# Two of the eight channel blocks of a depthwise convolution computed by GpSimd instead of VectorE

### What does this kernel compute?

```python
def causal_dwconv(x, w, b):                       # w: (taps, channels)
    k = w.shape[0]
    y = lax.conv_general_dilated(x, w[:, None, :].astype(x.dtype), (1,), [(k - 1, 0)],
                                 dimension_numbers=('NWC', 'WIO', 'NWC'),
                                 feature_group_count=x.shape[-1])
    return y + b

# second_block
qk = jax.nn.silu(causal_dwconv(jnp.concatenate([aq, ak], axis=-1), mlstm_conv_w[l], mlstm_conv_b[l]))   # 4 taps
...                                                               # branch a: mLSTM, y_a
u = causal_dwconv(ba * jax.nn.sigmoid(bb), conf_dw_w[l], conf_dw_b[l])                                  # 31 taps
y_b = jax.nn.silu(layernorm(u, conf_ln_g[l], conf_ln_b[l])) * jax.nn.silu(bz)
...                                                               # branch c, the gated sum of the three, w_out
```

### What does the change do?

`Conv` takes a number of blocks for VectorE, here 6. Blocks 6 and 7 go to a new function `pool`, called in GpSimd's program of the second block after the loads of the mLSTM branch and before those of the third branch. GpSimd has two instructions per step where VectorE has one: a TENSOR_SCALAR into a buffer `tap` and a TENSOR_TENSOR that adds it to `acc`, the latter after the semaphore of the former; each of the two blocks has its own buffer. VectorE's portions stay where they are and run out after 186 steps. TensorE's channel sum waits for GpSimd's semaphore at blocks 6 and 7.

```diff
--- before.py
+++ after.py
@@ -2256,16 +2256,46 @@
 class Conv:
 
 
-    def __init__(self, c, name, src, dst, taps, w_of, bias_of=None, made=None):
+    def __init__(self, c, name, src, dst, taps, w_of, bias_of=None, made=None, blocks=KT):
 
         self.c, self.src, self.dst, self.taps, self.w_of, self.bias_of, self.made = c, src, dst, taps, w_of, bias_of, made
-        self.done = c.span(name, KT)
+        self.blocks = blocks
+        self.done = c.span(name, blocks)
         self.pos, self.last = 0, {}
+        if blocks < KT:
+            self.steps, self.pool_done = c.span(name + "_step", (KT - blocks) * (taps - 1)), c.span(name + "_pool", KT - blocks)
+            self.tmp, self.weighed = [c.room("tap", [P, S]) for _ in range(2)], c.span(name + "_tap", (KT - blocks) * (taps - 1))
+
+    def end_of(self, j):
+        return self.done.at(j) if j < self.blocks else self.pool_done.at(j - self.blocks)
+
+    def pool(self, G):
+
+        n = m = 0
+        for j in range(self.blocks, KT, 2):
+            for i in range(self.taps):
+                for both in range(2):
+                    x, out, w = self.src[:, j + both, i:i + S], self.dst[:, j + both, :], self.w_of(i, j + both)
+                    if i == 0:
+                        G.wait_ge(*self.made(j + both))
+                        ins = G.tensor_scalar(out, x, w, self.bias_of(j + both), ALU.mult, ALU.add)
+                    else:
+                        tmp = self.tmp[both][:, :]
+                        G.tensor_scalar(tmp, x, w, None, ALU.mult).then_inc(self.weighed.sem, 1)
+                        m += 1
+                        G.wait_ge(*self.weighed.at(m - 1))
+                        G.wait_ge(*self.steps.at(n - 2))
+                        ins = G.tensor_tensor(out, out, tmp, ALU.add)
+                    if i == self.taps - 1:
+                        ins.then_inc(self.pool_done.sem, 1)
+                    else:
+                        ins.then_inc(self.steps.sem, 1)
+                        n += 1
 
     def dve(self, V, n):
 
         v = self.c.v
-        for self.pos in range(self.pos, min(self.pos + n, KT * self.taps)):
+        for self.pos in range(self.pos, min(self.pos + n, self.blocks * self.taps)):
             both, k = divmod(self.pos, 2 * self.taps)
             i, j = k // 2, 2 * both + k % 2
             x, out, w = self.src[:, j, i:i + S], self.dst[:, j, :], self.w_of(i, j)
@@ -2280,7 +2310,7 @@
                 V.scalar_tensor_tensor(out, x, w, out, ALU.mult,
                                        ALU.add).then_inc(*((self.done.sem, 1) if i == self.taps - 1 else v.tick()))
             self.last[j] = v.last()
-        self.pos = min(self.pos + 1, KT * self.taps) if n else self.pos
+        self.pos = min(self.pos + 1, self.blocks * self.taps) if n else self.pos
 
 
 class GateInto:
@@ -2340,7 +2370,7 @@
         self.gate = GateInto(c, ACT.Sigmoid, col(c, "bin_bb", 0, 8), self.pad[:, :, self.LEAD:self.LEAD + S], ready)
         self.padded = c.span("cleared", 1)
         self.conv = Conv(c, "conf_conv_done", self.pad, self.acc, self.TAPS, lambda i, j: col(c, "dww", 8 * i + j),
-                         lambda j: col(c, "dwb", j), self.gate.gated.at)
+                         lambda j: col(c, "dwb", j), self.gate.gated.at, blocks=6)
 
     def pe(self, T):
         self.p_ba.pe(T)
@@ -2717,7 +2747,7 @@
         self.p_bz.pe(T)
         T.wait_ge(*self.before[0])
         for j in range(KT):
-            T.wait_ge(*self.start.conv.done.at(j))
+            T.wait_ge(*self.start.conv.end_of(j))
             ins = T.matmul(c.ps[0][:, 0:S], c.ones[:, :], acc[:, j, :], start=j == 0, stop=j == KT - 1)
         ins.then_inc(self.summed.sem, 1)
         T.wait_ge(*self.before[1])
@@ -3059,6 +3089,7 @@
 
     def pool(self, G):
         self.mlstm.pool(G)
+        self.start.conv.pool(G)
         self.nsa.pool(G)
         self.r_norm.pool(G)
```

### What does the profiler show before the change?

The page is one execution under the profiler, slowest core; times in us unless marked ns, Lnnn a source line. Parts: engine busy times, 40 slices in busy tenths (PEclk is TensorE's granted clock), DMA queues, the critical chain, the costliest instruction groups (busy, mean ns, idle before and its releaser), DMA issues.

```text
span 3532.3 us, 60956 instructions
## 1 busy us (share of the span) xinstructions
PE 3284.6 (93%) x19496; PEld 2874.1 (81%) x19496; DVE 2376.5 (67%) x4958; ACT 1881.8 (53%) x3434; POOL 301.4 (9%) x386
## 2 busy tenths in 40 slices
PE   7899999999879999969999979999889999879999
PEld 6789887999779788869888867888769888768887
DVE  3656565665998434674888897666645888896665
ACT  3554355444535335524666685545545666784554
POOL 0200020000000000000333300000001333200000
PEclk9999999999989999999999999999989999999999
DMA  5245543555424552524555504555425555405554
GB/s 204 72 143 185 184 159 116 194 185 177 149 78 162 186 185 80 177 72 164 187 184 185 186 22 137 192 194 191 150 74 184 185 184 185 147 0 200 193 192 152
DMA packets 149255, 547.13 MB, mean 155 GB/s; under 512 B 16650, under 2 KB 16698, under 8 KB 148608
## 3 DMA queue, kind: packets, MB, share of 16 engines
q1 hardware_dynamic: 143136, 521.21, 44.2%
q0 software_dynamic: 5984, 24.08, 1.9%
HBM read 542.01 MB, written 3.20 MB: 154 GB/s over the span
## 4 chain that ended last, share of the span: by engine, by line
PE 60%; issue 19%; DVE 13%; POOL 4%; ACT 4%; POOLq 0%; DVEq 0%; DMA 0%; ACTq 0%
PE bank L542 17%; PE bank L544 17%; PE bank L543 17%; POOL parts L3750 4%; DVE second_hot L4016 2%; PE bank L1251 2%; DVE ring_low L474 2%; DVE first_hot L4011 1%; PE bank L2208 1%; DVE acc L2280 1%; PE bank L2850 1%; PE bank L624 1%; DVE H L4023 1%; PE bank L1399 1%; ACT ring_high L468 1%
## 5 line engine op out<-in xcount | busy, mean ns | idle before, releaser
L474 DVE TENSOR_TENSOR ring_low<-ring,ring_high 128x1024 fp32r<-128x1024 f32 x943 | 1144.2, 1222 | 522.7 <-ACT ring_high L468 519.0
L468 ACT ACTIVATE ring_high<-ring 128x1024 fp32r<-128x1024 f32 x943 | 980.9, 1050 | 107.4 <-PE bank L544 104.8
L3785 PE MATMUL bank<-h_feat,ring_high 128*128 128x512 f32 x2048 | 723.9, 399 | 0.0
L542 PE MATMUL bank<-h_feat,ring_high 128*128 128x256 f32 x1984 | 573.0, 289 | 20.9 <-DVE ring_low L474 16.3
L3786 PE MATMUL bank<-h_feat,ring_low 128*128 128x256 f32 x2048 | 575.2, 281 | 0.0
L543 PE MATMUL bank<-h_feat,ring_low 128*128 128x256 f32 x1984 | 566.8, 286 | 0.0
L544 PE MATMUL bank<-h_feat,ring_high 128*128 128x256 f32 x1984 | 566.6, 286 | 0.0
L542 PE MATMUL bank<-ring_low,hid_high 128*128 128x512 f32 x1280 | 500.4, 391 | 6.0 <-DVE hid_low L4047 4.4
L544 PE MATMUL bank<-ring_high,hid_high 128*128 128x512 f32 x1280 | 500.6, 391 | 0.0
L543 PE MATMUL bank<-ring_high,hid_low 128*128 128x512 f32 x1280 | 500.3, 391 | 0.0
L3785 PEld LDWEIGHTS bank<-h_feat,ring_high 128*128 128x128 f32 x2048 | 384.8, 188 | 95.9
(11 more groups left out here) (554 smaller groups left out, 4278.7 us busy)
## 6 DMA issues: line engine op xcount, KB each, us to landing
ring<-stream SPq DMA_DIRECT2D x994, 512.0 KB, 3.3
row<-rows POOLq DMA_DIRECT2D x15, 512.0 KB, 5.4
bias_c<-bias_by_distance POOLq DMA_DIRECT2D x1, 3072.0 KB, 19.6
x_kept<-x_tok POOLq DMA_DIRECT2D x2, 1024.0 KB, 5.9
x_tok<-x_kept POOLq DMA_DIRECT2D x2, 1024.0 KB, 6.1
bias_a<-bias_by_distance POOLq DMA_DIRECT2D x1, 1536.0 KB, 13.1
x_tok<-x POOLq DMA_DIRECT2D x1, 1024.0 KB, 5.4
mem<-mem POOLq DMA_DIRECT2D x1, 1024.0 KB, 9.8
```

What stands on the lines that cost most here:

```text
L468: A.activation(self.high[:, g % HIGH, :], self.ring[:, g % RING, :], ACT.Copy).then_inc(self.rounded, 1)
L474: V.tensor_tensor(self.low[:, g % RING, :], self.ring[:, g % RING, :], self.high[:, g % HIGH, :].bitcast(F32), ALU.subtract).then_inc(self ...
L542: T.matmul(out, lh, rl, start=start, stop=False, **kw)
L3785: T.matmul(out[:, :], wh[:, at], c.ht_both[:, :, n, :], start=n == 0, stop=False, skip_group_check=True)
```

### How fast was the old version?

| | |
|---|---|
| time, median of 3 runs | 3527.14 us (3523.99 to 3532.95) |
| profiled execution, its own time / its span | 3534.15 us / 3532.3 us |
| TensorE busy | 3284.6 us (93%) |
| VectorE busy | 2376.5 us (67%) |
| ScalarE busy | 1881.8 us (53%) |
| GpSimd busy | 301.4 us (9%), 386 instructions |
| chain that ended last, by engine | PE 60%, issue 19%, DVE 13%, POOL 4%, ACT 4% |
| the 240 fused steps of the long convolution (L2280, `acc`) | first start 881.1 us, last start 1114.5 us, median 476 ns each |

### Faster or slower?

Slower: a run takes 0.66% more time than it did.

The changed kernel took 3551.64 us (median of 5 runs, 3550.89 to 3560.12) against 3532.95 us before (5 runs). The ratio of the means is 1.0066 (3554.2 to 3530.7 us), 95% interval 1.0048 to 1.0085: slower by about 23 us.

The account below looks back on a forecast made before the run. VectorE, nearly saturated, was taken to pace the stretch of GpSimd's work. Stretch of 54 to 72 us, less some 12 us idle and 1 us gained, left about 50 us: 3577 us predicted, range 3540 to 3602.

Parts of the forecast that it names:

- The steps that VectorE loses are its last 62, in a stretch where TensorE is full, so their 25 us gain only 1 us.: From 1070.83 us on, TensorE is busy without a gap; only two first products ahead of a tile split gain about 1 us.
- VectorE's fused step stands for GpSimd as its plain addition was seen to do.: Where GpSimd works beside VectorE, the fused step should wait about 0.6 us when a GpSimd instruction got there first.
- The next line always takes 0.41 us, with GpSimd idle.: VectorE line after the additions that take 1.01 or 0.41 us; its constant 0.41 us was read as running beside idle GpSimd.
- 120 instructions at 0.45 to 0.6 us stretch VectorE by 54 to 72 us.: GpSimd's instructions for blocks 6 and 7, from before 881 us; 0.45 us was a guess for products; 54 to 72 us.
- VectorE's idle time takes up 12 us.: VectorE idles 2.1 us in 25 over GpSimd's estimated 130 to 150 us, absorbing some 12 us of the stretch.
- GpSimd works for 130 to 150 us and ends well before the channel sum.: GpSimd's work on blocks 6 and 7, estimated at 130 to 150 us, ends near 1030 us, before TensorE's channel sum.
- about 50 had been forecast: Net loss where VectorE paces the kernel: the stretch less idle time and the first us gained, about 50 us remaining.

### Why was the prediction right in direction and too high in size?

The main cause: while GpSimd reads its operands, VectorE's instructions with two operands in the same memory are held up, and GpSimd's 120 products and sums lay beside the stretch in which VectorE paces the kernel. That work run as a mere extra, with nothing taken from VectorE, cost 29 us (ratio 1.0083, 1.0067 to 1.0100); memsets in its place cost nothing (ratio 0.9994, 0.9981 to 1.0007). Memsets neither read nor compute, so the runs do not part the one from the other; that a VectorE instruction which takes one operand from TensorE's result memory kept its 0.68 us beside the same GpSimd work points to the reading. What the change took off VectorE was worth at most some 2.4 us.

- *The steps that VectorE loses are its last 62, in a stretch where TensorE is full, so their 25 us gain only 1 us.* Right. With GpSimd's steps left out VectorE's busy time fell by 22.7 us and the kernel's ratio was 0.9991 (0.9981 to 1.0001); the channel sum came 2.4 us sooner. Why 2.4 and not 1 was not followed up.
- *VectorE's fused step stands for GpSimd as its plain addition was seen to do.* Right. It had been seen for TENSOR_TENSOR only, where one line took up to 1.01 us beside a GpSimd addition and 0.41 at the least; the fused step behind a GpSimd sum took 0.96 us instead of 0.47, the tile split 1.75 instead of 1.22. The Trainium skill, page "SBUF — State Buffer", section "Who interferes with whom", says that a VectorE instruction with two SBUF inputs contends with a GpSimd instruction that reads SBUF, not with one that only writes it. By that rule the memsets should leave the fused steps alone, and the trace agrees: five of them took 2.06 us beside memsets, as with an idle GpSimd.
- *The next line always takes 0.41 us, with GpSimd idle.* This reading of the trace of before was wrong. A GpSimd addition was issued into that line, after VectorE had begun, and there the addition was the longer one, 0.93 us where the one before it took 0.74:

```profile
1902.16 0.74 DVE L3970 TENSOR_TENSOR pick<-pick,idx_f 128x256 f32<-128x256 f32 x2
1902.58 0.93 POOL L3750 TENSOR_TENSOR parts<-parts 128x256 f32<-128x256 f32 x1 [2.09 <-ACT parts L3853]
```

So the trace already held a case in which GpSimd gave way. The estimate that follows counts all 120 of its instructions as holding VectorE.

- *120 instructions at 0.45 to 0.6 us stretch VectorE by 54 to 72 us.* This is the term that was mis-sized: the stretch was 37.0 us, or 0.31 us per instruction. The sum costs 0.49 us (29.1 us for 60 sums alone), near the 0.6 that the trace of before showed. The product costs 0.18 us (10.5 us for 60 products alone), and its 0.45 was a guess that no row carried; its span in the trace, mostly 1.1 us where the sum's is 0.7, does not tell how long VectorE stands. Why it costs less than a sum stays open.
- *VectorE's idle time takes up 12 us.* Two thirds of that: between the last gating of the convolution's input and VectorE's first normalization statistics of the mLSTM branch, 12 us after GpSimd's last sum, VectorE was busy 37.5 us longer, its idle time fell from 12.6 to 4.3 us, and 29.2 us came through.
- *GpSimd works for 130 to 150 us and ends well before the channel sum.* Right: it worked from 870 to 1019.6 us, and the channel sum began at 1156.8. No wait for GpSimd arose. The 149.5 us came out with some luck, since 18.15 of them went to a single sum that no row foretold (last section).

So 37.5 - 8.3 - 2.7 leaves 26.5 us at the channel sum, where about 50 had been forecast; the last 2.7 us are what was made good between the statistics and the channel sum. With the steps left out that part was as short (125.0 us, 124.9 in the changed kernel, 127.6 before), but it was 126.0 us also with all steps kept and GpSimd's work as an extra, so only a part of it comes from the steps that VectorE was spared. The measured ratio of 1.0066 is about 23 us. The forecast's own terms give 41 to 59 us; the measured time fell into the range because the range reached down to 3540, further than these terms do. With the product at its true price the forecast of 54 to 72 us of stretch would have been 40 (60 x 0.49 + 60 x 0.18).

### What carries over to other kernels?

GpSimd is not a free second VectorE: before moving elementwise work to it, look in the trace for a two-operand VectorE line whose duration has two values, and check whether a GpSimd instruction ran beside the longer one; each moved instruction can then cost VectorE that difference. Here a moved step saved VectorE less than 0.4 us, and the sum that GpSimd made of it cost VectorE 0.49 us, its product another 0.18. Ask also where the relieved engine's instructions disappear: a program that deals steps out in order loses its last ones, and here those lay where TensorE was the limit, while the helper began early, where VectorE was.

### What did the hardware show besides?

GpSimd can also be the one that starves. In the changed kernel one of its sums took 18.15 us while VectorE ran the steps of another convolution and tile splits without a gap:

```profile
951.72 18.15 POOL L2288 TENSOR_TENSOR acc<-acc,tap 128x256 f32<-128x256 f32 x1
```
```profile
951.31 2.44 DVE L2310 SCALAR_TENSOR_TENSOR mk<-pad,cols,mk 128x256 f32<-128x256 f32 x6
...
956.18 1.21 DVE L474 TENSOR_TENSOR ring_low<-ring,ring_high 128x1024 fp32r<-128x1024 f32 x1
```

There VectorE kept its full pace, 2.44 us for six steps, and the sum ended 0.6 us after VectorE's next gap began, at 969.27 us. It came again at the same place when GpSimd did its steps as a mere extra, with VectorE doing all eight blocks (18.147 us for the longest sum), and when it did the products without the sums (19.368 us for the longest product). Why GpSimd gets its turn between the steps of the long convolution and not between these, which have the same form, stays open.
